# Expert retrieval on one Trainium2 core: six ring slots fetched singly, and four w_q chunks held on chip

## Chip, cores and metric

One core of a Trainium2 chip runs the whole program in one launch. The metric is the device time in microseconds. The kernel before took a median of 3613.08 us over three runs (3608.01 to 3623.43).

## What is computed

One layer for 9 tiles of 128 tokens (tile 0 is the context, tiles 1 to 8 the latent tokens), all in float32. First an mLSTM and an attention mixer with their projections, then product-key retrieval of experts (PEER), which fills most of the time:

```python
def peer(h, w_q, sub_a, sub_b, u_tab, v_tab):          # h: (N, 1024), w_q: (1024, 2048)
    q = (x @ w_q).reshape(N, P_HEADS, P_DKEY)           # 8 heads, 256
    sa = einsum('nhd,kd->nhk', q[..., :128], sub_a)     # 128 keys each
    sb = einsum('nhd,kd->nhk', q[..., 128:], sub_b)
    va, ia = top_k(sa, 16); vb, ib = top_k(sb, 16)
    cand = va[..., :, None] + vb[..., None, :]          # 256 candidates per head
    top, pos = top_k(cand, 16)
    eidx = ia * 128 + ib at pos; gates = softmax(top)
    a = gelu(einsum('pd,phkd->phk', xb, u_tab[eb]))     # dot with the expert's row of u
    return einsum('phk,phkd->pd', gb * a, v_tab[eb])    # weighted sum of its rows of v
```

Each token has 8 x 16 = 128 experts, and each expert is a row of u and a row of v, 4 KB each. The kernel keeps them side by side in one table `uv` of 8 KB rows.

## The kernel before

The program has three parts: `conditioning`, `project_in` (the input projection of all tiles) and `mix_and_experts`. The last holds everything that the change touches. Its engines run one program text each, and `drive` sets the order of work on all of them alike: first the mLSTM cells with the first mixer and the first routing steps, then for each tile 64 calls of `pair(t, r)`, with steps of `route` (queries, top-k, expert numbers and gates of the next tile) after every pair and steps of `mixer` (attention, output projection) after some. The mixers are used up in tile 2, about pair 30; tiles 3 to 8 have only routing beside the pairs.

A pair works on two slots. A slot is one `indirect_dma_start` of 128 rows of `uv`, one for each partition, into a ring buffer `fx_ring` of 8 KB per partition, 1.05 MB in all. A tile has 128 slots. The first 64 partitions and the last 64 hold two of the experts of the same 64 tokens; the even slot (cg 0) serves tokens 0 to 63 and the odd slot (cg 1) tokens 64 to 127. For each pair:
- DVE (L2161) multiplies the u half of each slot with the tokens' rows and sums it into `dot`.
- ACT (L1849) takes the gelu of both columns in one instruction, then (L1853) scales each slot's gate matrix `wsel`, filled by DVE (L2153) for 8 slots at a time.
- PE (L1692) multiplies `wsel` (128 x 64) with the v half. Slot cg writes partitions cg x 64 to cg x 64 + 63 of the two accumulators, and the order is half b of the columns outside, cg inside, so that neighbouring matmuls belong to the two slots. A float32 matmul gives two records in the trace.
- POOL (L1386, in `fetch`) waits until the whole pair is done (`s_acc`) and issues the fetches of the pair four further on. `GROUP` is 8 slots, `DEPTH` 4 pairs.

The weights of the query projection, w_q, are 16 chunks of 512 KB (8 row blocks for each of two column halves). For tiles 0 to 2 they are streamed chunk by chunk (`chunk`, `buffer_of`, `before`) from SP's queue, from the second tile on through two buffers `rt_wq`: a chunk is loaded when the query step that used its buffer last is done. In tile 2 at pair 30 (`WQ_AT`), when the mixers' memory is free, all 16 chunks are loaded into `rt_w_q`, where they stay for tiles 3 to 8. The query step is at L1559 and uses one chunk in two matmuls (four records).

Of the kernel before, what the change touches and what calls it, by code (L numbers as in the profile page):

```python
# [9 lines left out]
ACT = mybir.ActivationFunctionType  # L10
# [4 lines left out]
P = 128  # L15
D = 1024
KD = D // P
# [4 lines left out]
QKH = AH + AKV  # L22
PH, TOPK = 8, 16
SLOTS = PH * TOPK
GROUP = 8
NSIDE = 2 * PH
ADA = 6 * D
IN_COLS = 4 * MW + QKH * ADH + AKV * ADH + 4 * MH
# [826 lines left out]

def mix_and_experts(nc, g, io):

    GROUP = 8
    DEPTH = GROUP // NC
    PAIRS = SLOTS // NC  # L860
    SUBS = 15
    UNITS = 2 * TILES
# [9 lines left out]
    WQ_AT = 30  # L872
    WQ = 2
    STREAMED = 3
    HALF = NSIDE // 2 * P
    FILL = 8
    LOW = -3.0e38
# [44 lines left out]
    def buffer_of(m):  # L922
        if m < HQ:
            return m % 4
        if m < NSIDE:
            return (0, 1, 4, 5)[m % 4]
        return m % WQ

    def before(m):
        return max((i for i in range(m) if buffer_of(i) == buffer_of(m)), default=None)  # L930
# [52 lines left out]
    with ExitStack() as ctx:  # L983
# [11 lines left out]
        g.state.close()  # L995

        ring = [sb(f"fx_ring{i}", [P, 2 * D]) for i in range(GROUP)]
        h2r1 = [sb(f"fx_h2_1_{i}", [P, D]) for i in range(NC)]
        gate2 = sb("fx_gate2", [P, D])
        h2r = [[sb(f"fx_h2_0_{i}", [P, D]) for i in range(NC)], h2r1]  # L1000
# [156 lines left out]
        s_ge = sem("rt_gate_exp")  # L1157
        s_route = sem("rt_route_done")

        s_g = [sem(f"fx_fetched{i}") for i in range(GROUP)]  # L1160
        s_xi = sem("fx_x1_in")
        s_fill = sem("fx_gates_filled")
# [8 lines left out]
        with nc.Block() as block:  # L1171
            @block.sync
            def _(sp):
# [50 lines left out]
                    sp.dma_start(g.x1_dram[t], x1[:]).then_inc(s_x1o, 16)  # L1224

                def chunk(m):
                    if m < NSIDE * STREAMED:
                        if before(m) is not None:
                            sp.wait_ge(s_qd, before(m) + 1)
                        k, half = m % KD, m // KD % 2  # L1230
                        i = buffer_of(m)
                        sp.dma_start(wq[i], io.w_q[k * P:(k + 1) * P, half * HALF:(half + 1) * HALF]
                                     ).then_inc(s_wq[i], 16)
# [27 lines left out]
                    sp.dma_start(io.y[t], h2r[t % 2][0][:]).then_inc(s_st, 16)  # L1261

                def begin():
                    for d in range(2):
                        sp.wait_ge(s_hst[d], 16 * (TILES - 1))
                    sp.dma_start(gate2[:], g.gate_dram[COND:COND + 1, :].to_broadcast([P, D])).then_inc(s_g2, 16)
# [46 lines left out]
                        yield  # L1313

                def pair(t, r):
                    if t and r == 2:
                        load_x1(t - 1)
                    if t == 1 and r == 4:
                        sp.wait_ge(s_gated, 2)
                        sp.dma_start(gate2[:], g.gate_dram[COND + 1:COND + 1 + 1, :].to_broadcast([P, D])).then_inc(s_g2, 16)  # L1320
                    if t and r == 12:
                        store_y(t - 1)
                    if t == STREAMED - 1 and r == WQ_AT:
                        sp.wait_ge(s_qd, NSIDE * STREAMED)
                        sp.wait_ge(s_x1o, TILES * 16)
                        for half in range(2):
                            part = slice(half * HALF, (half + 1) * HALF)
                            for k in range(KD):
                                sp.dma_start(w_q[:, k, part], io.w_q[k * P:(k + 1) * P, part]).then_inc(s_wqr[half], 16)

                sp.wait_ge(g.s_kv_out, 16 * TILES)
# [21 lines left out]
            def _(pool):  # L1353
# [21 lines left out]
                    for _ in range(steps_of(t)):  # L1375
                        yield

                def fetch(n):
                    t, r = divmod(n, PAIRS)
                    for i, (first, heads) in enumerate(parts(t)):  # L1380
                        if r == first * TOPK // NC:
                            pool.wait_ge(s_route, routed(t, i))
                    for cg in range(NC):
                        i = r * NC + cg
                        j = i % GROUP
                        pool.indirect_dma_start(out=ring[j][:], out_offset=None, in_=io.uv,  # L1386
                                                in_offset=bass.IndirectOffsetOnAxis(ap=eidx[t % 2][:, i:i + 1], axis=0),
                                                ).then_inc(s_g[j], 16)

                def turn_rows(u):  # L1390
                    t, d = divmod(u, 2)
# [51 lines left out]
            def _(pe):  # L1443
# [96 lines left out]
                def route(t):  # L1540
# [2 lines left out]

                    def query(half, k):
                        m = t * NSIDE + half * KD + k
                        if t < STREAMED:
                            i = buffer_of(m)
                            pe.wait_ge(s_wq[i], wq_base[i] + 16 * loads(m))
                            w = wq[i]
                        else:  # L1550
                            pe.wait_ge(s_wqr[half], 16 * KD)
# [133 lines left out]
                def pair(t, r):  # L1685
                    if t and r == 0:
                        pe.wait_ge(s_gated, t * 2)
                    pe.wait_ge(s_diag, t * PAIRS + r + 1)
                    for b in range(2):
                        for cg in range(NC):  # L1690
                            i = r * NC + cg
# [3 lines left out]
                        if t == TILES - 1 and r == PAIRS - 1 and b == 0:  # L1695
                            mm.then_inc(s_acc, 1)
                    mm.then_inc(s_acc, 1)

                drive(begin, pair, mixer, route, mlstm)

# [1 line left out]
            def _(act):  # L1702
# [140 lines left out]
                    pass  # L1843

                def pair(t, r):
                    n = t * PAIRS + r
                    sl = slice((NC * r) % (2 * FILL), (NC * r) % (2 * FILL) + NC)
# [11 lines left out]
            def _(dve):  # L1859
# [258 lines left out]
                    dve.wait_ge(s_const, 2)  # L2118

                def close(t):  # L2120
                    dve.wait_ge(s_acc, (t + 1) * PAIRS)
# [12 lines left out]
                def finish_tile(t):  # L2134
                    xo, part = h2r[t % 2]
                    for b in range(2):
                        hc = slice(b * 512, (b + 1) * 512)
                        dve.wait_ge(s_acc, (t + 1) * PAIRS + b)
                        dve.tensor_tensor(part[:, hc], acc[b][:], gate2[:, hc], ALU.mult).then_inc(s_gated, 1)
                        dve.wait_ge(s_gated, t * 2 + 1 + b)  # L2140
                        dve.wait_ge(s_xi, t * 16 + 16)
                        dve.tensor_tensor(xo[:, hc], xo[:, hc], part[:, hc], ALU.add).then_inc(s_out, 1)

                def pair(t, r):
# [3 lines left out]
                        dve.wait_ge(s_h2d, (t + 1) * NC)  # L2148
                    if (r * NC) % FILL == 0:
                        lo = (r * NC) % (2 * FILL)  # L2150
                        if n > DEPTH:
                            dve.wait_ge(s_acc, n - DEPTH)
                        dve.tensor_tensor(wsel[:, lo:lo + FILL, :], pick[:].unsqueeze(1).to_broadcast([P, FILL, TOKS]),  # L2153
                                          gates[t % 2][:, r * NC:r * NC + FILL].unsqueeze(2).to_broadcast([P, FILL, TOKS]),
                                          ALU.mult).then_inc(s_fill, 1)
                    for cg in range(NC):
                        i = r * NC + cg
                        j = i % GROUP
# [203 lines left out]
```

## Time and profile before

| | |
|---|---|
| median of three runs | 3613.08 us |
| profiled execution | 3614.02 us, its span 3612.3 us |
| TensorE busy, mean granted clock | 72% of the span, 0.869 |
| VectorE, ScalarE, GpSimd busy | 68%, 27%, 40% |
| moved by DMA | 1368.59 MB, mean 379 GB/s |
| of it by the queue of the indirect fetches | 1208.03 MB, 80.1% of the 16 engines' span |

The span is that from the first to the last instruction of the profiled execution. PE is the matmul engine, PEld its weight loads, DVE VectorE, ACT ScalarE, POOL GpSimd, SP SyncE. Busy times do not add up to a bound by themselves: what matters is which wait ends last in a stage. The DMA share is the mean busy share of the core's 16 DMA engines; the granted clock is TensorE's, as a share of 2.4 GHz.

### The profile page before, as it was taken

Reading aid. Unit: us, or ns where it says so; the run is one execution under the profiler, and the core shown is the slowest. Engines: PE = TensorE matmul, PEld = TensorE weight load, DVE = VectorE, ACT = ScalarE, POOL = GpSimd, SP = SyncE. Lnnn points to the kernel's source line nnn. Section 1 sums busy time; section 2 is a strip of 40 time slices with the busy share of each in tenths; the row PEclk is TensorE's granted clock in tenths of the full one; section 3 lists DMA queues with packets and bytes.
Section 4 is the critical chain, followed back from the end, with each engine's and each line's share of the span. In section 5 each row is a group of like instructions: output and inputs, shape, how many; then the busy total and the mean of one; then the engine's idle time right before and its main releaser. Section 6 shows DMA issues by size and latency. Waiting matters only on the chain.

```text
span 3612.3 us, 30575 instructions
## 1 busy us (share of the span) xinstructions
PE 2604.8 (72%) x9506; PEld 996.9 (28%) x9506; DVE 2445.9 (68%) x5527; ACT 989.0 (27%) x2690; POOL 1451.6 (40%) x1295
## 2 busy tenths in 40 slices
PE   7999886788778888775676567557656755766555
PEld 3455564333323333221121122112111211211111
DVE  3656636866886778567767758676776767676655
ACT  1223434434434244212222122122212211221111
POOL 0110234443544355444444444444444444444443
PEclk9999999989999898898798788779878977987777
DMA  8222678999999999999999999999999999999998
GB/s 304 101 95 96 217 235 311 400 404 420 419 426 425 416 410 414 399 426 412 427 427 426 427 422 421 423 417 427 410 427 417 426 420 419 427 422 425 412 427 375
DMA packets 226295, 1368.59 MB, mean 379 GB/s; under 512 B 25402, under 2 KB 36290, under 8 KB 77650
## 3 DMA queue, kind: packets, MB, share of 16 engines
q0 software_dynamic: 165888, 1208.03, 80.1%
q1 hardware_dynamic: 53040, 138.75, 10.6%
q10 hardware_dynamic: 7204, 19.85, 1.4%
q8 instruction: 75, 1.23, 0.1%
q14 instruction: 88, 0.72, 0.1%
HBM read 1338.02 MB, written 28.52 MB: 378 GB/s over the span
## 4 chain that ended last, share of the span: by engine, by line
DMA 42%; PE 31%; DVE 14%; POOL 5%; issue 4%; ACT 4%; SPq 1%; ACTq 0%; POOLq 0%; DVEq 0%
DMA fx_ring<-arg_uv,fx_eidx 39%; PE fx_acc L1692 12%; PE in_z L596 10%; DVE fx_ring L2161 8%; POOL fx_ring L1386 4%; PE at_sP L1534 3%; ACT fx_weighted_pick L1853 2%; PE rt_qP L1559 1%; DVE rt_rest L2033 1%; DVE rt_ab L2035 1%; DVE rt_rest L2031 1%; DMA rt_wq<-arg_w_q 1%; DMA rt_w_q<-arg_w_q 1%; ACT fx_gelu L1849 1%; PE at_aP L1470 1%
## 5 line engine op out<-in xcount | busy, mean ns | idle before, releaser
L1692 PE MATMUL fx_acc<-fx_ring,fx_weighted_pick 128*64 128x512 f32 x4608 | 1438.5, 757 | 922.3 <-ACT fx_weighted_pick L1853 899.7
L1386 POOL DMA_INDIRECT fx_ring<-arg_uv,fx_eidx x1152 | 1314.0, 1141 | 1651.5 <-PE fx_acc L1692 1459.2
L2161 DVE CUSTOM_DVE_ANT_0 fx_ring<-fx_ring,fx_h 128x1024 f32<-128x1024 f32 x1152 | 1407.8, 1234 | 771.4 <-DMA fx_ring<-arg_uv,fx_eidx 766.4
L1692 PEld LDWEIGHTS fx_acc<-fx_ring,fx_weighted_pick 128*64 128x64 f32 x4608 | 330.8, 160 | 1905.4 <-ACT fx_weighted_pick L1853 1366.8
L1849 ACT ACTIVATE fx_gelu<-fx_dot 128x2 f32<-128x2 f32 x576 | 117.1, 203 | 2120.6 <-DVE fx_dot L2161 2119.8
L1853 ACT ACTIVATE fx_weighted_pick<-fx_weighted_pick,fx_gelu 128x64 f32<-128x64 f32 x1152 | 338.1, 340 | 54.8 <-ACT fx_gelu L1849 1.8
L1559 PE MATMUL rt_qP<-rt_w_q,rt_h2T 128*128 128x512 f32 x384 | 194.0, 630 | 5.6 <-DMA rt_w_q<-arg_w_q 5.6
L1534 PE MATMUL at_sP<-w_in_qk_then_w_out,at_mixT 128*128 128x512 f32 x288 | 136.1, 617 | 4.4 <-DVE at_mixT L1926 4.4
L536 POOL COPY in_turned<-in_heads 128x320 f32<-128x320 f32 x9 | 9.1, 1010 | 323.6 <-DVE in_heads L767 323.6
L596 PE MATMUL in_z<-w_in,in_hT 128*128 128x512 f32 (+1 forms) x320 | 126.5, 551 | 2.9 <-DMA w_in<-arg_w_in 2.9
L1559 PEld LDWEIGHTS rt_qP<-rt_w_q,rt_h2T 128*128 128x128 f32 x384 | 67.0, 194 | 136.0 <-issue 129.1
L2153 DVE TENSOR_TENSOR fx_weighted_pick<-fx_pick,fx_gates 128x512 f32<-128x512 f32 x144 | 99.2, 689 | 1.7
L596 PE MATMUL in_z<-w_in,ml_gate_sums 128*128 128x512 f32 (+1 forms) x256 | 99.1, 542 | 0.0
L2161 DVE DVE_READ_ACCUMULATOR2_ANT fx_dot<- 128x1 f32 x1152 | 93.9, 82 | 0.0
L1849 ACT ACT_TABLE_LOAD x66 | 84.7, 1283 | 1.2
L1871 DVE CUSTOM_DVE_ANT_0 at_s<-at_sP,at_mask,at_sink_negated 128x512 f32<-128x512 f32 x64 | 46.8, 749 | 46.0 <-PE at_sP L1454 34.7
L1534 PEld LDWEIGHTS at_sP<-w_in_qk_then_w_out,at_mixT 128*128 128x128 f32 x288 | 54.2, 196 | 85.1 <-issue 85.1
L596 PEld LDWEIGHTS in_z<-w_in,in_hT 128*128 128x128 f32 x320 | 60.6, 193 | 60.5 <-issue 54.7
L1559 PE MATMUL rt_qP<-rt_wq,rt_h2T 128*128 128x512 f32 x128 | 68.8, 664 | 11.1 <-DMA rt_wq<-arg_w_q 10.9
L596 PE MATMUL in_z<-w_in_qk_then_w_out,in_hT 128*128 128x512 f32 x160 | 74.2, 622 | 0.0
L596 PEld LDWEIGHTS in_z<-w_in,ml_gate_sums 128*128 128x128 f32 x256 | 47.7, 190 | 44.3 <-issue 42.1
L1470 PE MATMUL at_aP<-att_v,at_pT 128*128 128x64 f32 x384 | 56.4, 286 | 0.0
(363 smaller groups left out, 2594.6 us busy)
## 6 DMA issues: line engine op xcount, KB each, us to landing
rt_wq<-arg_w_q SPq DMA_DIRECT2D x40, 512.0 KB, 7.8
fx_ring<-arg_uv,fx_eidx POOLq DMA_INDIRECT x1152, 12.7
ml_qkT<-arg_w_ada SPq DMA_DIRECT2D x22, 512.0 KB, 4.3
ml_qkT<-qkT_scratch SPq DMA_DIRECT2D x18, 512.0 KB, 7.6
ada_w<-arg_w_ada SPq DMA_DIRECT2D x8, 1024.0 KB, 13.5
rt_w_q<-arg_w_q SPq DMA_DIRECT2D x16, 512.0 KB, 30.5
ml_kv<-kv_scratch SPq DMA_DIRECT2D x14, 514.0 KB, 6.6
kv_scratch<-in_kv ACTq DMA_DIRECT2D x9, 770.0 KB, 4.0
```

Of the source, the lines that this page charges most:

```text
L596: mm = pe.matmul(zp[b % 3][:, 0:n], hT[par][:, k, :], w_in_columns(g, k, c0, c0 + n), start=(k == 0), stop=(k == KD - 1))
L1386: pool.indirect_dma_start(out=ring[j][:], out_offset=None, in_=io.uv, in_offset=bass.IndirectOffsetOnAxis(ap=eidx[t % 2][:, i:i + 1], axis=0),
L1470: mm = pe.matmul(aP[:, h * ADH:(h + 1) * ADH], pT[h % 2][:, j * P:(j + 1) * P], rhs, start=(j == 0), stop=(j == 3))
L1534: mm = pe.matmul(ST[half][:], mixT[:, j, :], w_out[:, j, half * 512:(half + 1) * 512], start=(j == 0), stop=(j == KD - 1))
L1559: mm = pe.matmul(banks[half][b][:], hq2T[:, k, :], w[:, b * 512:(b + 1) * 512], start=(k == 0), stop=(k == KD - 1))
L1692: mm = pe.matmul(acc[b][cg * TOKS:(cg + 1) * TOKS, :], wsel[:, i % (2 * FILL), :], ring[i % GROUP][:, D + b * 512:D + (b + 1) * 512], star ...
L1849: act.activation(gelu[:, sl], dot[:, sl], ACT.Gelu_apprx_tanh).then_inc(s_gelu, 1)
L1853: last = act.activation(wsel[:, i, :], wsel[:, i, :], ACT.Copy, scale=gelu[:, i:i + 1])
L1871: dve.tensor_tensor_reduce(out=s[h % 2][:], in0=ST[h % 2][:], in1=mask[:], scale=-float(ADH) ** -0.5, scalar=nsink[:, h:h + 1], op0=ALU.ad ...
L2031: c.link(dve.tensor_tensor(h3, pself[:, side, part].unsqueeze(2).to_broadcast([P, heads * TOPK, TOPK]), iota[:].unsqueeze(1).to_broadcast( ...
L2153: dve.tensor_tensor(wsel[:, lo:lo + FILL, :], pick[:].unsqueeze(1).to_broadcast([P, FILL, TOKS]), gates[t % 2][:, r * NC:r * NC + FILL].un ...
L2161: dve.tensor_tensor_reduce(out=ring[j][:, 0:D], in0=ring[j][:, 0:D], in1=h2r[t % 2][cg][:], scale=1.0, scalar=0.0, op0=ALU.mult, op1=ALU.a ...
```

## The change

It is confined to `mix_and_experts`.

- The ring has six buffers instead of eight (two times 8 KB per partition less). Slot i of the whole run uses buffer i modulo 6. POOL fetches one slot at a time: after slot f is accumulated it issues slot f + 6. The counter `s_acc` counts slots instead of pairs.
- ACT takes the gelu of one slot and scales its gate matrix, then those of the next. PE waits for each slot's weights and runs both column halves of one slot before the other slot's.
- Chunks 3, 7, 11 and 15 of w_q (`HELD`) get four buffers of their own (4 KB per partition each, together the same memory). They are loaded once, at pair 4 of tile 0, and used in tiles 1 to 8. Tile 0 still streams them. The streams of tiles 1 and 2 and the load at pair 30 of tile 2 leave them out.
- SP waits at its begin for the last mLSTM division.

```diff
-GROUP = 8
+GROUP = 6
+    HELD = (3, 7, 11, 15)
@@ buffer_of
-        return m % WQ
+        if m % NSIDE in HELD:
+            return None
+        return sum(i % NSIDE not in HELD for i in range(NSIDE, m)) % WQ
@@ SP, chunk
-                    if m < NSIDE * STREAMED:
+                    if m < NSIDE * STREAMED and buffer_of(m) is not None:
@@ SP, begin
+                    sp.wait_ge(s_hd, UNITS)
@@ SP, pair
+                    if t == 0 and r == 4:
+                        for i, m in enumerate(HELD):
+                            k, half = m % KD, m // KD
+                            sp.dma_start(held[i][:], io.w_q[k * P:(k + 1) * P, half * HALF:(half + 1) * HALF]).then_inc(s_held, 16)
...
+                                if half * KD + k in HELD:
+                                    continue
@@ POOL, begin and pair
-                    for n in range(DEPTH):
-                        fetch(n)
+                    for f in range(GROUP):
+                        fetch(f)
...
-                    n = t * PAIRS + r
-                    if n + DEPTH < TILES * PAIRS:
-                        pool.wait_ge(s_acc, n + 1)
-                        fetch(n + DEPTH)
+                    for f in range((t * PAIRS + r) * NC, (t * PAIRS + r + 1) * NC):
+                        if f + GROUP < TILES * SLOTS:
+                            pool.wait_ge(s_acc, f + 1)
+                            fetch(f + GROUP)
@@ PE, query
-                        if t < STREAMED:
+                        if t and m % NSIDE in HELD:
+                            pe.wait_ge(s_held, 16 * len(HELD))
+                            w = held[HELD.index(m % NSIDE)]
+                        elif t < STREAMED:
@@ PE, pair
-                    pe.wait_ge(s_diag, t * PAIRS + r + 1)
-                    for b in range(2):
-                        for cg in range(NC):
-                            i = r * NC + cg
+                    for cg in range(NC):
+                        i = r * NC + cg
+                        pe.wait_ge(s_diag, t * SLOTS + i + 1)
+                        for b in range(2):
                             mm = pe.matmul(acc[b][cg * TOKS:(cg + 1) * TOKS, :], wsel[:, i % (2 * FILL), :],
-                                           ring[i % GROUP][:, D + b * 512:D + (b + 1) * 512],
+                                           ring[(t * SLOTS + i) % GROUP][:, D + b * 512:D + (b + 1) * 512],
...
-                    mm.then_inc(s_acc, 1)
+                        mm.then_inc(s_acc, 1)
@@ ACT, pair
-                    act.wait_ge(s_dot, (n + 1) * NC)
-                    act.activation(gelu[:, sl], dot[:, sl], ACT.Gelu_apprx_tanh).then_inc(s_gelu, 1)
-                    act.wait_ge(s_fill, n * NC // FILL + 1)
-                    act.wait_ge(s_gelu, n + 1)
-                    for i in range(sl.start, sl.stop):
-                        last = act.activation(wsel[:, i, :], wsel[:, i, :], ACT.Copy, scale=gelu[:, i:i + 1])
-                    last.then_inc(s_diag, 1)
+                    act.wait_ge(s_fill, (t * SLOTS + r * NC) // FILL + 1)
+                    for i in range(t * SLOTS + r * NC, t * SLOTS + (r + 1) * NC):
+                        c = i % (2 * FILL)
+                        act.wait_ge(s_dot, i + 1)
+                        act.activation(gelu[:, c:c + 1], dot[:, c:c + 1], ACT.Gelu_apprx_tanh).then_inc(s_gelu, 1)
+                        act.wait_ge(s_gelu, i + 1)
+                        act.activation(wsel[:, c, :], wsel[:, c, :], ACT.Copy, scale=gelu[:, c:c + 1]).then_inc(s_diag, 1)
@@ DVE, pair (the fill of the gate matrices)
-                        if n > DEPTH:
-                            dve.wait_ge(s_acc, n - DEPTH)
+                        if n * NC >= 2 * FILL:
+                            dve.wait_ge(s_acc, n * NC - FILL)
```

## Rows read from the trace of the kernel before

**Rows 1.** The page: span, engines, DMA over 40 slices, fetch queue, chain by line.
```profile
span 3612.3 us, 30575 instructions
...
PE 2604.8 (72%) x9506; PEld 996.9 (28%) x9506; DVE 2445.9 (68%) x5527; ACT 989.0 (27%) x2690; POOL 1451.6 (40%) x1295
...
DMA  8222678999999999999999999999999999999998
...
q0 software_dynamic: 165888, 1208.03, 80.1%
...
DMA fx_ring<-arg_uv,fx_eidx 39%; PE fx_acc L1692 12%; PE in_z L596 10%; DVE fx_ring L2161 8%; POOL fx_ring L1386 4%; PE at_sP L1534 3%; ACT fx_weighted_pick L1853 2%; PE rt_qP L1559 1%; DVE rt_rest L2033 1%; DVE rt_ab L2035 1%; DVE rt_rest L2031 1%; DMA rt_wq<-arg_w_q 1%; DMA rt_w_q<-arg_w_q 1%; ACT fx_gelu L1849 1%; PE at_aP L1470 1%
```

**Rows 2.** Stages: length, PE, PEld, DVE, ACT, POOL busy, PE's clock, DMA share, GB/s.
```profile
700.00:1300.00 600.00, 481.19 (x2001) 206.75 (x2001) 440.39 (x1010) 233.86 (x554) 284.36 (x231) 0.92 1.01 417
1300.00:1500.00 200.00, 170.75 (x662) 72.29 (x660) 148.34 (x336) 80.19 (x188) 101.98 (x80) 0.91 1.00 409
...
2000.00:2400.00 400.00, 250.00 (x816) 68.50 (x816) 290.41 (x690) 83.18 (x269) 174.40 (x157) 0.81 1.01 424
```

**Rows 3.** The output projection's matmuls: min/median/max ns, first and last start.
```profile
L1534 PE MATMUL at_sP<-w_in_qk_then_w_out,at_mixT x288: 592/592/1219, 451.6 to 1486.7; 128*128 128x512 f32 x144
```

**Rows 4.** The timeline of one pair in tile 4: start, duration, instruction, idle before.
```profile
2203.38 1.20 DVE L2161 CUSTOM_DVE_ANT_0 fx_ring<-fx_ring,fx_h 128x1024 f32<-128x1024 f32 x1
...
2205.65 1.23 DVE L2161 CUSTOM_DVE_ANT_0 fx_ring<-fx_ring,fx_h 128x1024 f32<-128x1024 f32 x1 [1.06 <-DMA fx_ring<-arg_uv,fx_eidx]
...
2206.92 0.20 ACT L1849 ACTIVATE fx_gelu<-fx_dot 128x2 f32<-128x2 f32 x1 [3.99 <-DVE fx_dot L2161]
...
2207.22 0.59 ACT L1853 ACTIVATE fx_weighted_pick<-fx_weighted_pick,fx_gelu 128x64 f32<-128x64 f32 x2
...
2207.85 1.94 PE L1692 MATMUL fx_acc<-fx_ring,fx_weighted_pick 128*64 128x512 f32 x8 [1.02 <-ACT fx_weighted_pick L1853]
...
2209.72 1.98 PE L1559 MATMUL rt_qP<-rt_w_q,rt_h2T 128*128 128x512 f32 x4
2210.07 0.94 POOL L1386 DMA_INDIRECT fx_ring<-arg_uv,fx_eidx  x1 [2.39 <-PE fx_acc L1692]
```

**Rows 5.** DMA issues in 2000 to 2400: count, median us to landing.
```profile
fx_ring<-arg_uv,fx_eidx POOLq DMA_INDIRECT x157, 12.7
```

**Rows 6.** All fetches: duration of the issue in ns, first start, time to landing.
```profile
L1386 POOL DMA_INDIRECT fx_ring<-arg_uv,fx_eidx x1152: 932/941/1992, 586.6 to 3590.3; - x192
...
DMA to landing us min/median/max: 5.4/12.7/24.8
```

**Rows 7.** The timeline in an index phase of tile 5.
```profile
2570.30 1.22 DVE L2031 TENSOR_TENSOR rt_rest<-rt_pos_partf,rt_iota 128x1024 f32<-128x1024 f32 x1
...
2572.81 1.22 DVE L2035 TENSOR_REDUCE rt_ab<-rt_rest 128x64 f32<-128x1024 f32 x1
...
2574.97 1.13 POOL L1386 DMA_INDIRECT fx_ring<-arg_uv,fx_eidx  x1 [4.94 <-PE fx_acc L1692]
```

**Rows 8.** Short stretches, columns as in rows 2.
```profile
2575.00:2590.00 15.00, 7.39 (x24) 1.66 (x24) 10.87 (x26) 2.37 (x9) 8.20 (x8) 0.89 0.93 348
2590.00:2700.00 110.00, 62.38 (x174) 13.87 (x176) 72.04 (x172) 17.37 (x66) 44.83 (x42) 0.77 1.01 427
...
660.00:680.00 20.00, 20.00 (x54) 6.91 (x52) 14.22 (x49) 3.17 (x12) 6.04 (x6) 0.93 0.90 344
```

**Rows 9.** DMA in 700 to 1300: 40 slices of 15 us, SP's queue, the fetches.
```profile
GB/s 427 427 405 363 422 425 427 363 411 425 423 426 425 425 428 406 400 425 427 427 424 425 428 428 424 424 424 426 427 424 426 426 412 423 425 423 415 368 405 398
...
q1 hardware_dynamic: 8659, 27.07, 11.2%
...
fx_ring<-arg_uv,fx_eidx POOLq DMA_INDIRECT x211, 13.0
```

**Rows 10.** PE's groups in 700 to 1300: busy, mean ns, idle before and releaser.
```profile
L1692 PE MATMUL fx_acc<-fx_ring,fx_weighted_pick 128*64 128x512 f32 x840 | 232.9, 681 | 99.7 <-ACT fx_weighted_pick L1853 97.3 <-DVE fx_h L2125 2.1
```

**Rows 11.** One piece of the chain of waits in tile 4.
```profile
2374.19 3.70 PE fx_acc L1692 x8
```

More of the change, by code:

```diff
@@ L856, in mix_and_experts @@
 def mix_and_experts(nc, g, io):
-    GROUP = 8
-    DEPTH = GROUP // NC
     PAIRS = SLOTS // NC
@@ L997, in mix_and_experts @@
         ring = [sb(f"fx_ring{i}", [P, 2 * D]) for i in range(GROUP)]
+        held = [sb(f"rt_w_q_held{i}", [P, HALF]) for i in range(len(HELD))]
         h2r1 = [sb(f"fx_h2_1_{i}", [P, D]) for i in range(NC)]
@@ L1158, in mix_and_experts @@
         s_route = sem("rt_route_done")
+        s_held = sem("rt_w_q_held_in")
         s_g = [sem(f"fx_fetched{i}") for i in range(GROUP)]
@@ L1376, in route, with fetch @@
                         yield
[L1378 to L1382, printed above, removed]
-                    for cg in range(NC):
-                        i = r * NC + cg
[L1385 to L1388, printed above, removed]
+                def fetch(f):
+                    t, i = divmod(f, SLOTS)
+                    for part, (first, heads) in enumerate(parts(t)):
+                        if i == first * TOPK:
+                            pool.wait_ge(s_route, routed(t, part))
+                    j = f % GROUP
+                    pool.indirect_dma_start(out=ring[j][:], out_offset=None, in_=io.uv,
+                                            in_offset=bass.IndirectOffsetOnAxis(ap=eidx[t % 2][:, i:i + 1], axis=0),
+                                            ).then_inc(s_g[j], 16)
                 def turn_rows(u):
@@ L1550, in query @@
                         else:
-                            pe.wait_ge(s_wqr[half], 16 * KD)
+                            pe.wait_ge(s_wqr[half], 16 * (KD - len(HELD) // 2))
                             w = w_q[:, k, half * HALF:(half + 1) * HALF]
@@ L1687, in pair @@
                         pe.wait_ge(s_gated, t * 2)
-                    pe.wait_ge(s_diag, t * PAIRS + r + 1)
-                    for b in range(2):
-                        for cg in range(NC):
-                            i = r * NC + cg
+                    for cg in range(NC):
+                        i = r * NC + cg
+                        pe.wait_ge(s_diag, t * SLOTS + i + 1)
+                        for b in range(2):
                             mm = pe.matmul(acc[b][cg * TOKS:(cg + 1) * TOKS, :], wsel[:, i % (2 * FILL), :],
-                                           ring[i % GROUP][:, D + b * 512:D + (b + 1) * 512],
+                                           ring[(t * SLOTS + i) % GROUP][:, D + b * 512:D + (b + 1) * 512],
                                            start=(r == 0), stop=(r == PAIRS - 1))
-                        if t == TILES - 1 and r == PAIRS - 1 and b == 0:
-                            mm.then_inc(s_acc, 1)
-                    mm.then_inc(s_acc, 1)
+                            if b == 0 and t * SLOTS + i == TILES * SLOTS - 1:
+                                mm.then_inc(s_acc, 1)
+                        mm.then_inc(s_acc, 1)
                 drive(begin, pair, mixer, route, mlstm)
@@ L1845, in pair @@
                 def pair(t, r):
-                    n = t * PAIRS + r
-                    sl = slice((NC * r) % (2 * FILL), (NC * r) % (2 * FILL) + NC)
-                    act.wait_ge(s_dot, (n + 1) * NC)
-                    act.activation(gelu[:, sl], dot[:, sl], ACT.Gelu_apprx_tanh).then_inc(s_gelu, 1)
-                    act.wait_ge(s_fill, n * NC // FILL + 1)
-                    act.wait_ge(s_gelu, n + 1)
-                    for i in range(sl.start, sl.stop):
-                        last = act.activation(wsel[:, i, :], wsel[:, i, :], ACT.Copy, scale=gelu[:, i:i + 1])
-                    last.then_inc(s_diag, 1)
+                    act.wait_ge(s_fill, (t * SLOTS + r * NC) // FILL + 1)
[5 more added lines that the diff above has]
+                        act.activation(wsel[:, c, :], wsel[:, c, :], ACT.Copy, scale=gelu[:, c:c + 1]).then_inc(s_diag, 1)
                 drive(begin, pair, mixer, route, mlstm)
@@ L2120, in close @@
                 def close(t):
-                    dve.wait_ge(s_acc, (t + 1) * PAIRS)
+                    dve.wait_ge(s_acc, (t + 1) * SLOTS)
                     dve.wait_ge(s_g2, 16 + 16 * min(t, 1))
@@ L2137, in finish_tile @@
                         hc = slice(b * 512, (b + 1) * 512)
-                        dve.wait_ge(s_acc, (t + 1) * PAIRS + b)
+                        dve.wait_ge(s_acc, (t + 1) * SLOTS + b)
                         dve.tensor_tensor(part[:, hc], acc[b][:], gate2[:, hc], ALU.mult).then_inc(s_gated, 1)
@@ L2157, in pair @@
                         i = r * NC + cg
-                        j = i % GROUP
+                        j = (t * SLOTS + i) % GROUP
                         col = i % (2 * FILL)
```

## The prediction

> **What bounds the kernel now.** I read the page first, then the stages, then one pair of slots, then the places where the pattern breaks. On the page [rows 1] no engine is full (PE 72%, DVE 68% of the span), the DMA digit is 9 from the eighth of 40 slices on, the queue of expert rows takes 80% of the 16 DMA engines' span, and the chain of waits names the fetch into fx_ring for 39%. By stage [rows 2]: up to 586 us the kernel prepares; then the expert rows are fetched, with attention mixed in until its last output projection at 1487 us [rows 3] (900 us), and with routing alone after it. From 700 on the DMA share is 1.00 to 1.01 at 409 to 424 GB/s. PE is busy 481 of 600 us in the mixed stage and 250 of 400 later, at a granted clock of 0.92 and 0.81, a mix of its levels of 2.4 and 1.2 GHz. So the expert stage is bound by DMA, and the question is what keeps it fed. A fetch is issued when its slot is free, so the ring is a loop: DMA, dot product (DVE), gelu and scaling (ACT), matmuls (PE), issue (POOL).
>
> One pair at the full clock [rows 4]: the first slot's dot product starts at 2203.38, the second's at 2205.65 after 1.06 us of waiting for its landing; ACT starts at 2206.92, PE runs 1.94 us from 2207.85, POOL issues the first slot again at 2210.07 and the second when that issue (0.94) and a gap of 0.3 are over, at 2211.3. The first is held 6.7 us, the second 5.7, 6.2 on average. In the later stage 157 fetches in 400 us are one per 2.55 us, and a fetch takes 12.7 us from issue to landing [rows 5], so 12.7/2.55 = 5.0 are under way and the mean hold is 8 x 2.55 - 12.7 = 7.7 us, 1.5 more than in the clean pair. The shortest fetch took 5.4 us [rows 6]: in the mean 7.3 us of queue cover a late consumer before the DMA runs dry. That isn't always enough. Where DVE has 3.7 us of index work per pair (L2031 to L2035, each 1.22), POOL waits 4.94 us for a slot [rows 7], and in the next 15 us the DMA share is 0.93 and the rate 348 GB/s, against 427 right after; PE busy for all of 660 to 680 has the same effect, 344 GB/s [rows 8].
>
> **The change part by part.**
> Bytes. The four held chunks are skipped in the streams of tiles 1 and 2 (8 loads) and in the final load (4), and are loaded once (4): 8 loads of 0.524 MB fewer. In the mixed stage SP's queue moved 27.07 MB in 11.2% of 600 us [rows 9], 2.48 us per MB, so 1.3 us per chunk and 10.4 in all, on the path because DMA is the bound: -10. PE's waits for streamed chunks can only shrink; the DMA is busy meanwhile, so that counts nothing.
>
> Single fetches. A slot no longer waits for its partner. From the clean pair: dot to gelu 1.27, gelu to scaling 0.30, one of two scalings 0.30, to PE 0.04, its matmuls, to POOL 0.28. Sum 4.1 instead of 6.2 us; with the 1.5 of disturbance kept, 5.6. ACT runs 1152 gelus instead of 576, some 0.2 us each more, on an engine busy 27% [rows 1]; the hold above has it. DVE's work and POOL's number of issues stay.
>
> Six slots. At 2.5 us per fetch the loop is 6 x 2.5 = 15.0; less 5.6 leaves 9.4 us, 3.8 fetches, under way instead of 5.0, and the cover is 9.4 - 5.4 = 4.0 instead of 7.3: two slots cost 5 us of it, single release gives back 2. A disturbance that starves the DMA even now costs up to 3.3 us more. Tiles 3 to 8 have two index phases each, 12 places, 0 to 3.3 us each; I take 2, above the middle because such a phase starves with eight slots already [rows 8]: +24 (0 to +40).
> In the mixed stage 211 fetches in 600 us are 2.84 each with 13.0 us to landing [rows 9], hold 22.7 - 13.0 = 9.7. After: hold 7.6, 17.0 - 7.6 = 9.4 under way, cover 4.0 instead of 7.6. Seven of the 40 slices of 15 us lie at or under 405 GB/s [rows 9]; over the 900 us that is about 10 places at up to 3.6 us, and PE adds to them: +30 (0 to +60).
>
> PE. Its gather work no longer packs unless a slot finds the next one ready. Later, 2 x 1.94 and a query step are 5.9 us against 5.1 per pair, in 16 of 64 pairs; a backlog makes neighbouring slots overlap again, and what is left lies in the two ranges above. Without overlap it is a rival, below. Its gaps between pairs shrink from 2.9 us to about 0.6, and where it is busy 80% instead of 62% the granted clock is 0.92 instead of 0.81 [rows 2], so I expect over 0.9 throughout; a group of eight at the lower level took 3.70 us [rows 11].
> The Trainium skill (TensorE: Matmul & The Clock Gate, Part 3) says that small matmuls on different column groups run concurrently, while matmuls start and end in program order; the diff puts both matmuls of one column group first. By that rule even a backlogged pair costs more than today, which speaks for the PE rival. Part 1 of the same page calls the low clock the state of an idle array; the trace's 0.92 beside 0.81 agrees.
>
> Waits. SP's new wait for the last division stands at its begin, where POOL waits for the same ahead of its first fetch at 586.6 [rows 6]; behind it on SP are gate2, needed a tile later, and the mixer's loads: 0. The held loads at pair 4 of tile 0 wait for nothing and are counted above. The fill on DVE still looks eight slots back, which a landed slot implies: 0.
>
> Sum, against the profiled execution's own 3614.0 us (span 3612.3 [rows 1]; 0.9 above the median of the runs, 3613.1): 3614 - 10 + 24 + 30 = 3658.
>
> **The rivals.**
> Ring deep enough (no change): the disturbances fit into 4.0 us, and the bytes alone count: 3614 - 10 = 3604. For it: in the clean pair DVE waits for the landing, so the consumers are early. Against: the starved rows.
> Faster (the other side): the shorter hold and the higher clock also remove dips of today. The undisturbed rate is 427 GB/s [rows 8]; at 417 the mixed stage loses 2.3% of 900 us, 21 us. Half of it and the bytes: 3614 - 10 - 11 = 3593; all of it and part of the later dips about 3575. It decides if the hold falls by more than two slots' time, 5 us, which the clean pair does not show.
> PE becomes the bound (slower by more): neighbouring slots never overlap. The 840 gather records of 700 to 1300 are 210 slots; 210 x 1.94 = 407 instead of 233 us, 174 more, where PE waited 97 us for weights [rows 10]: 77 too many, less up to 35 if the clock's 0.92 becomes 1. I take 60 per 600, 90 for the 900 us. Later 16 pairs x 0.8 = 13 per tile, less what the cover takes up in each half: 5 x 6 = 30. 3614 - 10 + 90 + 30 = 3724. It decides when a pair's gather, routing and attention exceed the 5.6 us of PE that a pair has in the mixed tiles.
> That the held chunks are not skipped after all I give 2%: 3614, or that and the ring's price.
>
> **How the numbers follow.** Forecast 3658, its own range 3632 to 3700: 0.41. Ring deep enough, 3604: 0.28. Faster, 3593 and less: 0.13. PE the bound, 3724 (up to 3760): 0.16. Nothing done: 0.02. About 0.5%, 18 us, can be told from no change, so faster 0.14, same 0.30, slower 0.56. The range leaves out the lower half of the faster case and the upper part of the PE case: 3588 to 3735.
>
> **What would show it.** Right: 4.2 MB less moved, a landing median of 9 to 10 us instead of 12.7, PE's granted clock over 0.9, and lower rates around the index phases. The hold is wrong if the landing median stays above 11. The PE rival shows as PE over 90% busy in the mixed stage with hardly a wait for weights; the deep ring as 424 GB/s and more in tiles 3 to 8 although the landing is near 9. The forecast falls if neither stage's DMA rate is lower than now.

## The result, and the profile after

The changed kernel took 3655.8 us (median of 4 runs, 3653.8 to 3658.0) against 3616.8 us of the kernel before (4 runs); the ratio on record is 1.0118, 95% interval 1.0101 to 1.0136 (the two medians by themselves divide to 1.0108, inside it). It is slower by 39 us. The profiled execution has a span of 3652.8 us against 3612.3, 40.5 more.

The page of the changed kernel: span, engines' busy time, DMA over 40 slices, and the fetch queue and SP's queue.

```profile
span 3652.8 us, 31143 instructions
...
PE 3035.8 (83%) x9506; PEld 1165.6 (32%) x9506; DVE 2446.2 (67%) x5527; ACT 1161.0 (32%) x3266; POOL 1434.1 (39%) x1295
...
GB/s 301 100 100 97 217 237 321 384 382 395 386 397 422 412 399 386 402 423 394 416 427 415 427 416 426 419 412 427 418 427 410 427 417 411 427 418 426 407 427 385
DMA packets 225148, 1364.43 MB, mean 374 GB/s; under 512 B 25274, under 2 KB 36162, under 8 KB 76498
...
q0 software_dynamic: 165888, 1208.03, 79.8%
```

PE's busy share rose from 72% to 83% with the same 9506 matmul records [rows 1], as a slot's matmuls now often run alone; DVE has the same work. 4.2 MB less were moved (1364.43 against 1368.59). The stages of the changed kernel, with the columns of [rows 2]:

```profile
700.00:1300.00 600.00, 513.28 (x1937) 221.93 (x1935) 432.27 (x1003) 258.25 (x645) 268.45 (x223) 0.96 0.98 398
1300.00:1500.00 200.00, 170.72 (x673) 77.31 (x674) 145.42 (x332) 92.48 (x226) 97.56 (x79) 0.95 0.99 393
...
2000.00:2400.00 400.00, 320.03 (x820) 95.18 (x820) 280.80 (x652) 105.67 (x347) 173.06 (x159) 0.99 1.01 423
```

The mixed stage moves 398 GB/s instead of 417, the later one 423 instead of 424. The granted clock is 0.96 and 0.99 instead of 0.92 and 0.81, so a slower clock of TensorE isn't the reason. The timeline of single slots with nothing beside them, tile 8:

```profile
3599.54 1.22 DVE L2170 CUSTOM_DVE_ANT_0 fx_ring<-fx_ring,fx_h 128x1024 f32<-128x1024 f32 x1 [1.22 <-DMA fx_ring<-arg_uv,fx_eidx]
...
3600.81 0.20 ACT L1861 ACTIVATE fx_gelu<-fx_dot 128x1 f32<-128x1 f32 x1 [1.81 <-DVE fx_dot L2170]
3601.04 0.35 ACT L1863 ACTIVATE fx_weighted_pick<-fx_weighted_pick,fx_gelu 128x64 f32<-128x64 f32 x1
...
3601.44 1.93 PE L1703 MATMUL fx_acc<-fx_ring,fx_weighted_pick 128*64 128x512 f32 x4 [0.46 <-ACT fx_weighted_pick L1863]
...
3603.65 0.94 POOL L1394 DMA_INDIRECT fx_ring<-arg_uv,fx_eidx  x1 [1.46 <-PE fx_acc L1703]
```

From dot product to reissue 3603.65 - 3599.54 = 4.1 us, as the prediction had worked out; it was 6.7 and 5.7 by pairs [rows 4]. That is the clean case. Over all slots reissued from 2000 to 2400 us the mean is 4.5 us against 6.9 before, and in the mixed stage (700 to 1300) 6.1 against 7.7.

The trace holds no landing times for the fetches of this kernel, so the landing median can't be read, but a bound can: from an issue to the start of the slot's dot product the median is 10.6 us (13.6 before), and a slot has landed by then. So the median landing is at most 10.6 us; the prediction's sign that its hold is wrong, a median above 11, did not come.

Where the 40 us went is seen by stages. From the timeline of each run I took the start of the first dot product, and the ends of the 384th (tiles 0 to 2, with the mixed stage) and of the last (tiles 3 to 8). The medians are those of all runs of a kernel, the tiles those of its one profiled execution:

| kernel | median us | tiles 0 to 2 | tiles 3 to 8 |
|---|---|---|---|
| before: eight slots, pairs | 3616.8 | 1078.4 | 1930.4 |
| changed: six, singles, four chunks held | 3655.8 | 1111.4 | 1939.5 |
| six_pairs | 3845.9 | 1158.2 | 2075.7 |
| six_singles (none held) | 3668.2 | 1115.8 | 1944.1 |
| seven_singles (two held) | 3614.2 | 1080.9 | 1930.0 |
| eight_singles (none held) | 3602.9 | 1069.8 | 1929.3 |
| pairs_slot_first | 3614.0 | 1075.3 | 1929.1 |
| six_narrow | 3644.0 | 1102.9 | 1930.1 |
| six_half_dots | 3609.6 | 1072.9 | 1926.5 |
| six_spread | 3635.1 | 1103.9 | 1927.9 |
| eight_spread | 3602.2 | 1067.8 | 1927.2 |
| seven_spread | 3615.2 | 1078.5 | 1931.0 |

Each ratio below is against the kernel before on the same chip in the same rounds; its median there was 3617.0 us beside the first four experiments, 3613.0 beside pairs_slot_first, six_narrow, six_spread and eight_spread, and 3615.7 beside six_half_dots and seven_spread. Of the change's loss 33 us lie in tiles 0 to 2 and 9 us in tiles 3 to 8. Single executions scatter: the kernels before and pairs_slot_first, level in time, differ by 3.2 us in tiles 0 to 2 and by 5.1 in tile 0 alone, so a difference of some 5 us in these columns shows nothing by itself.

### The profile page after: what moved, and what is told of

The parts are those of the page before. It is cut to its first block, busy times and chain, and to the rows that moved or that the text cites. A ratio compares the mean times of both kernels' runs of the same rounds, so it can differ in the third digit from the quotient of the medians.

```text
span 3652.8 us, 31143 instructions
## 1 busy us (share of the span) xinstructions
PE 3035.8 (83%) x9506; PEld 1165.6 (32%) x9506; DVE 2446.2 (67%) x5527; ACT 1161.0 (32%) x3266; POOL 1434.1 (39%) x1295
## 2 busy tenths in 40 slices
DMA packets 225148, 1364.43 MB, mean 374 GB/s; under 512 B 25274, under 2 KB 36162, under 8 KB 76498
## 4 chain that ended last, share of the span: by engine, by line
PE 39%; DMA 37%; DVE 13%; ACT 4%; issue 4%; POOL 3%; SPq 1%; ACTq 0%; DVEq 0%; POOLq 0%
DMA fx_ring<-arg_uv,fx_eidx 35%; PE fx_acc L1703 17%; PE in_z L596 10%; DVE fx_ring L2170 6%; PE rt_qP L1570 5%; PE at_sP L1542 3%; POOL fx_ring L1394 3%; ACT fx_weighted_pick L1863 1%; ACT L1861 1%; DVE rt_rest L2042 1%; DVE rt_ab L2044 1%; DVE rt_rest L2040 1%; ACT fx_gelu L1861 1%; PE at_aP L1478 1%; PE at_sP L1570 1%
## 5 line engine op out<-in xcount | busy, mean ns | idle before, releaser
L1703 PE MATMUL fx_acc<-fx_ring,fx_weighted_pick 128*64 128x512 f32 x4608 | 1902.4, 633 | 536.5 <-ACT fx_weighted_pick L1863 506.8
L1394 POOL DMA_INDIRECT fx_ring<-arg_uv,fx_eidx x1152 | 1298.1, 1127 | 1713.5 <-PE fx_acc L1703 1589.0
L1703 PEld LDWEIGHTS fx_acc<-fx_ring,fx_weighted_pick 128*64 128x64 f32 x4608 | 514.0, 141 | 1812.2 <-ACT fx_weighted_pick L1863 1050.2
L1861 ACT ACTIVATE fx_gelu<-fx_dot 128x1 f32<-128x1 f32 x1152 | 232.7, 202 | 1933.7 <-DVE fx_dot L2170 1928.7
L1863 ACT ACTIVATE fx_weighted_pick<-fx_weighted_pick,fx_gelu 128x64 f32<-128x64 f32 x1152 | 400.7, 348 | 37.6
L1570 PE MATMUL rt_qP<-rt_w_q,rt_h2T 128*128 128x512 f32 x288 | 142.5, 618 | 0.0
L1542 PE MATMUL at_sP<-w_in_qk_then_w_out,at_mixT 128*128 128x512 f32 x288 | 134.2, 610 | 1.1 <-DVE at_mixT L1935 1.1
L1542 PEld LDWEIGHTS at_sP<-w_in_qk_then_w_out,at_mixT 128*128 128x128 f32 x288 | 53.4, 193 | 79.7 <-issue 79.7
L1570 PEld LDWEIGHTS rt_qP<-rt_w_q,rt_h2T 128*128 128x128 f32 x288 | 48.9, 189 | 92.2 <-issue 92.2
L1570 PE MATMUL rt_qP<-rt_w_q_held,rt_h2T 128*128 128x512 f32 x128 | 63.2, 616 | 0.0
L596 PE MATMUL in_z<-w_in_qk_then_w_out,ml_gate_sums 128*128 128x512 f32 x128 | 55.6, 592 | 0.0
```

What stands on the lines that cost most here:

```text
L596: mm = pe.matmul(zp[b % 3][:, 0:n], hT[par][:, k, :], w_in_columns(g, k, c0, c0 + n), start=(k == 0), stop=(k == KD - 1))
L1542: mm = pe.matmul(ST[half][:], mixT[:, j, :], w_out[:, j, half * 512:(half + 1) * 512], start=(j == 0), stop=(j == KD - 1))
L1861: act.activation(gelu[:, c:c + 1], dot[:, c:c + 1], ACT.Gelu_apprx_tanh).then_inc(s_gelu, 1)
L1863: act.activation(wsel[:, c, :], wsel[:, c, :], ACT.Copy, scale=gelu[:, c:c + 1]).then_inc(s_diag, 1)
```

## The experiments

**The parts of the change, one at a time.** Six slots alone, by pairs (from the kernel before):

```diff
-    GROUP = 8
+    GROUP = 6
...
-                        j = i % GROUP
+                        j = (t * SLOTS + i) % GROUP
...
```

> The kernel before with six slots, everything else (fetches by pairs, all w_q chunks streamed) as before; the freed memory is left unused. Cover theory (a fetch loop of fewer slots leaves the DMA engines dry after a late consumer): the loop loses two slots' time, 5 us, and gets nothing back, so it loses more than the changed kernel did: about 3695 us (3680 to 3720). Rival, single work (the extra TensorE time of unpacked matmuls and the doubled gelus cost the time, not the ring): 3614 to 3625 us.

3845.9 us, ratio 1.0633 (1.0600 to 1.0666): 229 us slower, far more than the 80 expected. The rival is out for this loss: here both slots of a pair are still multiplied together and no gelu is doubled. Its stages:

```profile
700.00:1300.00 600.00, 466.05 (x1835) 194.82 (x1836) 417.23 (x978) 212.40 (x507) 253.14 (x212) 0.89 0.98 392
2000.00:2400.00 400.00, 251.37 (x798) 72.55 (x796) 266.82 (x607) 82.37 (x258) 162.41 (x148) 0.78 0.98 386
2400.00:2800.00 400.00, 244.07 (x776) 67.08 (x776) 255.79 (x564) 77.75 (x254) 167.54 (x149) 0.79 0.99 394
```

Here the later stage starves too, 386 GB/s. By the prediction's own reckoning the loop is 15.0 us, the hold by pairs 7.7, which leaves 7.3 us under way and 1.9 of cover over the shortest fetch of 5.4 [rows 6].

Singles alone (the changed kernel with other constants):

```diff
-GROUP = 6
+GROUP = 8
...
-    HELD = (3, 7, 11, 15)
+    HELD = ()
```

> The changed kernel with eight slots and no held chunks, so single fetches alone against the kernel before. Cover theory: the hold of a slot falls by 2 us and nothing is lost, 3600 to 3614 us. Rival, single work: most of the 40 us stay, 3640 us or more.

3602.9 us, ratio 0.9958 (0.9944 to 0.9971): 14 us faster than before by the medians, 8.0 between the two profiled spans, and in the table nearly all of it (8.6) lies in tiles 0 to 2. This kernel beats both. Its stages:

```profile
700.00:1300.00 600.00, 515.41 (x2013) 227.70 (x2012) 439.93 (x1016) 264.04 (x662) 283.93 (x231) 0.96 1.01 418
2000.00:2400.00 400.00, 321.78 (x812) 97.02 (x811) 291.83 (x680) 107.52 (x347) 177.62 (x157) 0.95 1.01 424
```

PE's load is that of the changed kernel, its clock close to it, and the DMA rate is 418. So with eight slots neither the longer matmul time per slot nor the doubled gelus cost anything that shows.

Six singles with nothing held (`HELD = ()`, `GROUP = 6`):

> The changed kernel without held chunks (all streamed as before), the memory left unused. Byte term of the prediction: 8 chunk loads of 1.3 us more than the changed kernel, 3666 us. Rival, the burst of held loads at pair 4 of tile 0 is what makes tile 0 long (385.4 against 361.9 us): 3640 to 3655 us, tile 0 shorter than in the changed kernel by 10 us or more.

3668.2 us, ratio 1.0143 (1.0113 to 1.0174), 12.3 above the changed kernel by the medians and 8.0 between the profiled spans: the eight loads saved are worth about that. Of the table's difference 4.6 us lie in tiles 3 to 8, where both kernels load the same, so the size is good to a few us. Tile 0 is 380.2 us here and 385.4 in the changed kernel: 5.2 us more with the four held loads, where the prediction's 1.3 us each make the same, though a single execution scatters by as much. A disturbance of 10 us or more, the rival, is out. From eight singles to six singles, where only the ring differs, are 65.3 us. So the change splits into -14.1 (singles), +65.3 (two slots) and -12.3 (bytes); that these give the +38.9 is so by the way they are taken, and is no check.

Seven slots and two held chunks (`GROUP = 7`, `HELD = (7, 15)`):

> The changed kernel with seven slots and two held chunks (7 and 15) in the same memory. Cover theory: one slot, 2.5 us of cover, comes back, so at least two thirds of the loss goes, and 4 chunk loads fewer than before give 5 us: 3608 to 3622 us. Rival, single work: 3640 us or more.

3614.2 us, ratio 0.9997 (0.9981 to 1.0014). One slot more and two held chunks fewer take 41.6 us off the changed kernel, more than its whole loss. By an estimate, with the four loads saved here counted at half of 12.3 us, the first slot given up (eight to seven) costs some 17 us and the second some 48.

**Does the order of the matmuls matter?** The kernel before, with only the loops of its matmuls exchanged:

```diff
-                    for b in range(2):
-                        for cg in range(NC):
-                            i = r * NC + cg
+                    for cg in range(NC):
+                        i = r * NC + cg
+                        for b in range(2):
...
```

> The kernel before (eight slots, pairs) with one thing of the change: both column halves of a slot's matmuls before the other slot's. 
3614.0 us, ratio 0.9998 (0.9982 to 1.0014), and its group of eight:

```profile
3491.49 1.94 PE L1692 MATMUL fx_acc<-fx_ring,fx_weighted_pick 128*64 128x512 f32 x8 [1.47 <-ACT fx_weighted_pick L1853]
```

So the order does not keep the two slots from running side by side. In the changed kernel two slots that are both ready run side by side too; its timeline at the end of tile 0, where the output projection (L1542) fills what is left of PE:

```profile
940.43 1.94 PE L1703 MATMUL fx_acc<-fx_ring,fx_weighted_pick 128*64 128x512 f32 x8
...
942.30 3.70 PE L1542 MATMUL at_sP<-w_in_qk_then_w_out,at_mixT 128*128 128x512 f32 x8
...
945.93 1.94 PE L1703 MATMUL fx_acc<-fx_ring,fx_weighted_pick 128*64 128x512 f32 x8
946.14 0.69 DVE L1943 TENSOR_TENSOR at_xn<-at_sP,at_gate 128x512 f32<-128x512 f32 x1 [3.59 <-PE at_sP L1542]
```

There a pair takes 5.5 us of PE, and DVE, which waits in order for the projection's result, leaves its dot products standing for 3.59 us (three of them follow without a wait for a landing).

**Who is late with six slots?** The changed kernel without half of the gather's matmul columns:

```diff
+                            wide = 512 if r in (0, PAIRS - 1) else 256
-                            mm = pe.matmul(acc[b][cg * TOKS:(cg + 1) * TOKS, :], wsel[:, i % (2 * FILL), :],
+                            mm = pe.matmul(acc[b][cg * TOKS:(cg + 1) * TOKS, 0:wide], wsel[:, i % (2 * FILL), :],
...
```

> The changed kernel with the gather matmuls on half of the columns (256 instead of 512 of each accumulator) except in a tile's first and last pair, so TensorE's gather work is nearly halved and the sums are incomplete. If TensorE is the late consumer behind the mixed stage's loss, tiles 0 to 2 fall from 1111 to 1085 us or less (eight slots gave 1070) and the whole to 3620 to 3632 us. If the ring starves behind DVE or ACT instead, tiles 0 to 2 stay over 1100 us and the whole over 3640 us.

3644.0 us, ratio 1.0080 (1.0051 to 1.0109): 31 us over the kernel before on its chip, where the changed kernel is 39 over, so 8 us gained, 12 if the two medians are taken directly. Tiles 0 to 2 fall by 8.5 us to 1102.9, tiles 3 to 8 by 9.4 to 1930.1. The clock fell meanwhile, from 0.96 to 0.84 in the mixed stage, so that the run does not tell what half of the columns would be worth at the old clock:

```profile
700.00:1300.00 600.00, 471.49 (x1953) 253.69 (x1952) 434.36 (x1025) 259.96 (x648) 274.93 (x226) 0.84 0.99 405
```

Its gather records in that stage, and after them those of the changed kernel:

```profile
L1704 PE MATMUL fx_acc<-fx_ring,fx_weighted_pick 128*64 128x256 f32 (+1 forms) x832 | 210.6, 476 | 101.3 <-ACT fx_weighted_pick L1864 98.6 <-DVE fx_h L2135 2.4
```
```profile
L1703 PE MATMUL fx_acc<-fx_ring,fx_weighted_pick 128*64 128x512 f32 x818 | 279.8, 646 | 73.0 <-ACT fx_weighted_pick L1863 70.8 <-DVE fx_h L2134 2.0
```

A record lasts 0.17 us less in the mean, clock included.

The changed kernel without half of the dot product on DVE:

```diff
-                        dve.tensor_tensor_reduce(out=ring[j][:, 0:D], in0=ring[j][:, 0:D], in1=h2r[t % 2][cg][:],
+                        dve.tensor_tensor_reduce(out=ring[j][:, 0:D // 2], in0=ring[j][:, 0:D // 2], in1=h2r[t % 2][cg][:, 0:D // 2],
...
```

> The changed kernel with DVE's dot product over half of the u row (512 of 1024 elements), so the gates' scaling is wrong and DVE has about 0.6 us less per slot. If DVE's backlog is what keeps landed slots waiting in the mixed stage, tiles 0 to 2 fall from 1111 us to 1085 or less and the whole to 3615 to 3630 us. If the slots wait for TensorE and the attention's chain there, tiles 0 to 2 stay over 1100 us.

3609.6 us, ratio 0.9987 (0.9976 to 0.9998): 46 us less than the changed kernel (45 with each taken against the kernel before on its own chip); tiles 0 to 2 fall by 38.5 us, tiles 3 to 8 by 13.0. The dot products in DVE's groups of 700 to 1300, first of this kernel (as in [rows 10]: busy, mean ns, idle before and releaser):

```profile
L2170 DVE CUSTOM_DVE_ANT_0 fx_ring<-fx_ring,fx_h 128x512 f32<-128x512 f32 x213 | 151.4, 718 | 240.1 <-DMA fx_ring<-arg_uv,fx_eidx 239.1
```

and of the changed one:

```profile
L2170 DVE CUSTOM_DVE_ANT_0 fx_ring<-fx_ring,fx_h 128x1024 f32<-128x1024 f32 x206 | 253.8, 1246 | 141.5 <-DMA fx_ring<-arg_uv,fx_eidx 140.6
```

With 0.53 us less per slot DVE waits 239 us for landings instead of 141: the time saved is spent waiting, so DVE is more often ready when a slot lands. Halving a step on the path shortens the hold as well, and the timelines tell the two apart. From the start of a slot's dot product to its reissue the mean in 700 to 1300 is 6.1 us in the changed kernel, 5.7 with half dots and 5.2 with narrow matmuls. The edit on PE shortened this path more, and gave 8.5 us in tiles 0 to 2 where the edit on DVE gave 38.5. So the shorter path is not what half dots gain by, and what is left is DVE's time for each slot: it eats the cover of six slots when slots queue for it. One thing came with it that these runs don't separate, POOL's issue of a fetch, 1191 ns in the changed kernel and 1004 with half dots (1200 with narrow matmuls):

```profile
L1394 POOL DMA_INDIRECT fx_ring<-arg_uv,fx_eidx x205 | 244.2, 1191 | 331.6 <-PE fx_acc L1703 303.6 <-issue 27.7
```
```profile
L1394 POOL DMA_INDIRECT fx_ring<-arg_uv,fx_eidx x212 | 212.8, 1004 | 363.2 <-PE fx_acc L1703 336.6 <-issue 26.3
```

These 0.19 us are small beside the 0.9 us that narrow matmuls took off the path for a quarter of the gain. How large PE's part would be at the full clock stays open, as the slower output projection holds DVE too.

**The index phases.** In tiles 1 to 8 one of DVE's 1.22 us operations follows a pair instead of three, from the changed kernel; the counts of steps move with it (a tile's routing gets 59 steps instead of 51, 38 of them ahead instead of 34, and tile 2 takes its steps at full pace for four pairs more):

```diff
...
                                                  iota[:].unsqueeze(1).to_broadcast([P, heads * TOPK, TOPK]), ALU.is_equal))
+                        if t:
+                            yield
                         c.link(dve.tensor_tensor(h4, h4, i4[:, :, side, :].unsqueeze(2).to_broadcast([P, heads, TOPK, TOPK]),
                                                  ALU.mult))
+                        if t:
+                            yield
                         c.link(dve.tensor_reduce(ab[:, side, part], h3, AX.X, ALU.add))
                         yield
...
```

> The changed kernel with the index phase of DVE spread in tiles 1 to 8: one of its 1.22 us operations after a pair instead of three. If these phases are what starves the six slots in tiles 3 to 8, their sum falls from 1939 us to 1930 or less and the whole by 8 to 15 us, to 3641 to 3648 us. If they are covered, nothing moves: 3652 us or more.

3635.1 us, ratio 1.0065 (1.0045 to 1.0085): 21 us less than the changed kernel (17 with each taken against the kernel before on its own chip). Tiles 3 to 8 fall by 11.6 us to 1927.9, level with eight slots by pairs. In the changed kernel such a phase looks like this, first the timeline, then the stretch behind it with the columns of [rows 2]:

```profile
2428.17 1.22 DVE L2040 TENSOR_TENSOR rt_rest<-rt_pos_partf,rt_iota 128x1024 f32<-128x1024 f32 x1
...
2429.42 1.22 DVE L2042 TENSOR_TENSOR rt_rest<-rt_rest,rt_val 128x1024 f32<-128x1024 f32 x1
2430.68 1.22 DVE L2044 TENSOR_REDUCE rt_ab<-rt_rest 128x64 f32<-128x1024 f32 x1
...
2434.23 1.22 DVE L2040 TENSOR_TENSOR rt_rest<-rt_pos_partf,rt_iota 128x1024 f32<-128x1024 f32 x1
```
```profile
2425.00:2445.00 20.00, 11.22 (x26) 3.36 (x25) 18.49 (x32) 6.56 (x17) 8.09 (x8) 0.83 0.90 366
```

The other traces show how far this is the whole story. Tiles 3 to 8 have eleven such phases. Add up, as an estimate, what the DMA rate lacks of 427 GB/s in the 31 us about each phase: it makes 29 us in the changed kernel and 18 in the kernel before; outside of the phases both lack under 2 us. The difference, 11 us, is the loss of 9. So the place is shown. But spreading is not the only cure: the narrow matmuls and the half dots bring tiles 3 to 8 back as well (1930.1 and 1926.5 us), and the shortfall at the phases to 17 and 14. And in six_pairs, with next to no cover, the starving is no matter of single places: of the some 165 us that it lacks, 127 lie outside of the phases.

With eight and with seven slots:

> Eight slots by single fetches, no held chunks, and the index phase spread as above. If the remaining dips with eight slots come from it, 3 us per tile and less: 3585 to 3598 us against 3603 without the spreading; else 3600 to 3606 us.

3602.2 us, ratio 0.9968 (0.9955 to 0.9982), level with eight_singles. The expected 3585 to 3598 us did not come, and not because eight slots cover the phases. The same phase, first in eight_singles and then in the kernel before, each from 5 us ahead of its first L2044 (before: L2035):

```profile
2385.00:2405.00 20.00, 10.87 (x25) 3.55 (x26) 18.48 (x34) 6.57 (x17) 8.29 (x7) 0.91 0.95 383
```
```profile
2391.00:2411.00 20.00, 11.15 (x27) 2.29 (x24) 18.49 (x34) 5.23 (x13) 7.79 (x6) 0.60 0.99 394
```

Over the eleven phases eight_singles lacks 15 us. With the phases spread some 13 us are missing still, elsewhere. Why they are not gained stays open.

> Seven slots by single fetches, two held chunks, the index phase spread over single steps. The spreading gave the six slots 21 us and the eight none; with seven slots (3614 us without it) the cover theory expects 5 to 15 us of it, 3598 to 3609 us, level with eight slots. If the seventh slot already covers the phases, 3612 us or more.

3615.2 us, ratio 0.9992 (0.9978 to 1.0007): nothing against seven_singles, and the expected 5 to 15 us did not come. Here too the phases are not covered, 19 us are missing at them in seven_singles; but with seven slots moving this work gains nothing, with six it gains some 17 to 21 us.

## Why the prediction came out as it did

Forecast 3658 us, measured 3655.8. The mechanism was right, the closeness of the total was luck: the terms give 30 - 10 = 20 us for tiles 0 to 2 and 24 for tiles 3 to 8, the profile shows 33 and 9, and the misses of +13 and -15 cancel.

- What bounds the kernel: shown. The DMA rate in the mixed stage fell from 417 to 398 GB/s when two slots went (418 with eight singles), and in six_pairs to 392, with the later stage at 386 to 394.
- Bytes, -10: the step held, 12.3 us by the medians and 8.0 between the profiled spans. Tile 0 is 5.2 us longer with the four held loads, what was worked out, within the scatter of one execution.
- Single fetches, hold 4.1 us in the clean case: measured 4.1, and 4.5 in the mean of 2000 to 2400 against 6.9. What that is worth was given in cover only (2 us). With eight slots it gave 14 us; with six it is the difference between +229 and +51, 178 us (six_pairs against six_singles). My expectation for six_pairs took the loss as growing evenly with the cover lost; by these runs it grows steeply as the cover goes to nothing.
- Six slots in tiles 3 to 8, +24: mis-sized. The place was right, the index phases, and six_spread removes the loss; but they cost 9 us, 0.8 each instead of 2 (and they are eleven, not twelve, as tile 8 has only one). In six_singles, which loads the same in these tiles, it is 13.7, still well below 24.
- Six slots in the mixed stage, +30: mis-sized the other way, 1115.8 against 1078.4 us in tiles 0 to 2, +37 without the bytes. And the step named PE as what adds to the late places. The runs put DVE first: in tiles 0 to 2 half of the dot product gave 38.5 us, half of the gather on PE 8.5, while PE's clock fell. At the output projection the two are tied, since DVE waits there for PE.
- PE: the clock above 0.9 came (0.97 over the span). The rival of PE as the bound is out: ready slots run side by side in either order, pairs_slot_first is level with before, and eight_singles is faster than before under the same PE load as the changed kernel's.
- The Trainium skill (TensorE: Matmul & The Clock Gate, Part 3) spoke for that rival: it has matmuls start and end in program order. The trace disagrees: in pairs_slot_first eight records take 1.94 us although the first slot's second half stands before the second slot's first. Its Part 1 calls the low clock the state of an idle array. The rise from 0.81 to 0.99, while PE's busy share in 2000 to 2400 went from 62% to 80%, agrees; six_narrow doesn't fit it, with a share of 68%, above the kernel before's, at a lower clock, 0.75.
- Ring deep enough: wrong for six; with seven the time is level with before (3614.2, with four loads saved), though the phases still show dips. Faster: it named the right mechanism, shorter hold removing today's dips, and eight_singles shows it at work (-14 by the medians); the missing slots kept it from the changed kernel.
- Waits: SP's new wait cost nothing that shows; the first dot product starts at 594.0 against 595.1, where all twelve traces lie between 592 and 601.

## To carry to other kernels

Where a ring of buffers feeds a bound DMA, reckon in time: slots times the period, less the hold after landing, less the shortest transfer, is what a late consumer may cost unseen. It is a first estimate, and a burst that lasts over several slots adds up: for eight singles it gives 20.0 - 5.6 - 5.4 = 9 us, and an index phase that kept DVE busy for 18.5 of 20 us still brought the rate down to 383 GB/s. The price of less cover is not even: here, by estimate, the first slot cost some 17 us and the second 48, and with the longer hold of pairs the two cost 229. Free each slot as soon as it is used before giving any of them up, and keep bursts of an in-order consumer shorter than that cover. Memory taken from the ring for about 12 us of saved loads cost 65.

## What was not expected of the hardware

Matmuls of two slots, each writing its own half of the accumulator's partitions, do not hold each other up even where the program gives both of one slot first: 1.94 us for eight records in both orders. The DMA share hardly tells a starved queue: in six_pairs it is 0.98 at 386 GB/s, against 1.01 at 424 with eight slots. POOL's issue of a fetch is not of fixed length: with half of the dot product left out on DVE it went from 1191 to 1004 ns in the mixed stage. And TensorE's clock can take back part of a relief: with half of the gather's columns it fell from 0.99 to 0.75 in 2000 to 2400, as here:

```profile
2000.00:2400.00 400.00, 273.55 (x823) 116.17 (x823) 282.54 (x657) 106.48 (x350) 182.94 (x159) 0.75 1.01 423
```
